# Delta-rule chunk inverse: the level products and corrections of blocks up to 64 as pairs of 64x64x64 products in the two diagonal tiles of the array

**Profiler page.** One profiled execution on the slowest core, in us unless ns is written; L12 is line 12 of the kernel. 1 busy time (PEld: TensorE's weight loads), 2 busy tenths in 40 slices (PEclk: granted clock), 3 DMA queues, 4 the chain that ended last, 5 costly groups with the idle time before them and its releaser, 6 DMA issues.

```text
span 2763.5 us, 35011 instructions
## 1 busy us (share of the span) xinstructions
PE 2589.7 (94%) x13073; PEld 1806.1 (65%) x13074; DVE 1337.4 (48%) x2462; ACT 667.0 (24%) x1266; POOL 485.1 (18%) x519
## 2 busy tenths in 40 slices
PE   6999987898899599999899999999999999999998
PEld 4686755676775233333588775788885784888873
DVE  2073763466345333333424772667752443676741
ACT  2102013142321233333322462221200122122100
POOL 2061610553651100000100062011001001011100
PEclk9999998999999799999999999999999999999999
DMA  9111132243353879999622000322220422222220
GB/s 368 62 43 46 46 138 91 77 168 123 112 205 141 310 248 312 309 309 313 224 76 76 16 1 1 107 92 77 91 84 23 133 83 77 77 92 91 70 84 31
DMA packets 203462, 347.36 MB, mean 126 GB/s; under 512 B 13650, under 2 KB 123778, under 8 KB 194114
## 3 DMA queue, kind: packets, MB, share of 16 engines
q1 hardware_dynamic: 191826, 314.85, 33.6%
q10 hardware_dynamic: 9200, 22.29, 2.5%
q0 software_dynamic: 2304, 8.39, 0.8%
HBM read 321.91 MB, written 23.59 MB: 125 GB/s over the span
## 4 chain that ended last, share of the span: by engine, by line
PE 86%; DMA 3%; issue 3%; DVE 3%; ACT 2%; POOL 1%; SPq 0%; ACTq 0%; POOLq 0%; DVEq 0%
PE ps L3181 19%; PE ps L730 8%; PE ps L2136 7%; PE ps L1775 6%; PE ps L3255 5%; PE ps L3238 5%; PE ps L2711 5%; PE ps L722 4%; PE ps L3519 3%; PE ps L2145 3%; PE ps L2868 2%; PE ps L1203 2%; PE ps L1217 2%; PE ps L802 2%; PE ps L421 2%
## 5 line engine op out<-in xcount | busy, mean ns | idle before, releaser
L3181 PE MATMUL ps<-mem 128*128 128x256 f32 x1408 | 316.7, 384 | 8.3 <-DVE mem L3337 8.3
L3181 PEld LDWEIGHTS ps<-mem 128*128 128x128 f32 x1408 | 271.2, 193 | 46.6 <-issue 8.7
L3181 PE MATMUL ps<-hT,mem 128*128 128x256 f32 x1056 | 235.4, 379 | 0.0
L2136 PE MATMUL ps<-mem,hT 128*64 (+1 forms) x496 | 224.7, 607 | 7.3 <-ACT hT L2244 5.9
L2138 PE MATMUL ps<-mem,hT 128*64 128x512 f32 x496 | 224.7, 607 | 0.0
L3181 PEld LDWEIGHTS ps<-hT,mem 128*128 128x128 f32 x1056 | 200.5, 190 | 27.2
L730 PE MATMUL ps<-hT,mem 128*128 128x512 f32 x384 | 172.1, 603 | 4.6 <-ACT mem L1342 2.0
L1775 PE MATMUL ps<-mem,hT 128*128 128x512 f32 x384 | 169.7, 598 | 4.6 <-ACT hT L1810 2.4
L2136 PEld LDWEIGHTS ps<-mem,hT 128*64 128x64 f32 x496 | 66.6, 139 | 140.1 <-issue 138.5
L3255 PE MATMUL ps<-mem 128*128 128x512 f32 x352 | 151.7, 592 | 0.0
L3411 POOL TENSOR_TENSOR mem<-mem 128x512 f32<-128x512 f32 x44 | 56.7, 1288 | 513.4 <-DVE mem L3368 513.4
(11 more groups left out here) (536 smaller groups left out, 4496.4 us busy)
## 6 DMA issues: line engine op xcount, KB each, us to landing
mem<-in_ada_w SPq DMA_DIRECT2D x48, 1024.0 KB, 5.0
mem<-in_ffn_w_up SPq DMA_DIRECT2D x44, 1024.0 KB, 5.1
mem<-in_w_gate SPq DMA_DIRECT2D x32, 1024.0 KB, 8.9
mem<-in_w_up SPq DMA_DIRECT2D x32, 1024.0 KB, 14.1
mem<-in_w_down SPq DMA_DIRECT2D x32, 1024.0 KB, 8.1
mem<-in_w_mod SPq DMA_DIRECT2D x24, 1024.0 KB, 5.0
mem<-in_w_in SPq DMA_DIRECT2D x18, 1024.0 KB, 7.4
mem<-in_attn_w_in SPq DMA_DIRECT2D x14, 1024.0 KB, 10.8
```

Of the source, the lines that this page charges most:

```text
L2136: pe.matmul(ps[0:HALF, GU_BANK, :], xg[:, 4 * c + k, :], weights(c, k), start=(c == 0 and k == 0), stop=(c == 1 and k == 3), tile_position ...
L3181: last = pe.matmul(ps[:, u % 8, 0:HTOK], a[:, k, :], b[:, k, :], start=(k == 0), stop=(k == KD // 2 - 1))
```

**Starting point.**

| what | value |
|---|---|
| median of three executions | 2773.74 us |
| the profiled execution, its own time | 2765.31 us |
| its span in the profile | 2763.5 us |
| mean granted clock of TensorE | 0.974 |
| PE busy, share of the span | 2589.7 us, 94% |
| DVE, ACT, POOL busy | 1337.4, 667.0, 485.1 us |
| chain that ended last: PE; L1203; L1217 | 86%; 2%; 2% |
| pass 0: first product of level 1 to first of level 6 | 532.03 to 622.07 us |
| pass 1: the same | 705.63 to 782.34 us |

**Task.**

```python
DN_HEADS, DN_HEAD_DIM, DN_CHUNK, SEQ, CTX_LEN = 4, 128, 64, 512, 256
def gated_delta_chunk_scan(q, k, v, beta, log_a, s0):      # run in two directions
    ...
    kk = jnp.einsum('bhntd,bhnsd->bhnts', kn, kn).astype(jnp.float32)
    a_mat = jnp.where(strict, bn[..., :, None] * kk * decay, 0.0) + jnp.eye(DN_CHUNK)
    rhs = jnp.concatenate([kn * (bn * jnp.exp(cum))[..., None], vn * bn[..., None]], axis=-1)
    sol = lax.linalg.triangular_solve(a_mat, rhs, left_side=True, lower=True, unit_diagonal=True)
    ...
    state, o = lax.scan(step, s0, xs)
```

**Modification.** For levels 1 to 5, each 128x128x128 product of `products` and `corrections` becomes two products of 64x64x64, one on partitions and columns 0 to 63 in the array's tile at (0, 0), one on 64 to 127 in the tile at (64, 64). The off-diagonal quarters of the two PSUM banks are no longer written. VectorE subtracts the two diagonal halves with one instruction each instead of one for the whole tile. Masks, ScalarE's copies, the transposes and level 6 stay.

```diff
@@ products(u)
                 for a in range(4):
                     if u < NC * (LEVELS - 1):
-                        last = pe.matmul(ps[:, u % 2, a * P:(a + 1) * P], al[u % 2][:, a, :], XI[:, c, a, :], start=True, stop=True)
+                        for half, x in HALVES:
+                            last = pe.matmul(ps[half, u % 2, a * P:(a + 1) * P][:, half], al[u % 2][half, a, half], XI[half, c, a, half],
+                                             start=True, stop=True, tile_position=(x, x))
@@ corrections(u)
                 for a in range(4):
                     if u < NC * (LEVELS - 1):
-                        last = pe.matmul(ps[:, 4 + u % 2, a * P:(a + 1) * P], m[:, a, :], XT[:, c, a, :], start=True, stop=True)
+                        for half, x in HALVES:
+                            last = pe.matmul(ps[half, 4 + u % 2, a * P:(a + 1) * P][:, half], m[half, a, half], XT[half, c, a, half],
+                                             start=True, stop=True, tile_position=(x, x))
@@
+        HALVES = [(slice(0, 64), 0), (slice(64, P), 64)]
+
         def sides(d):
 
-            first, second = (slice(0, 64), 0), (slice(64, P), 64)
-            return (first, second) if d == 0 else (second, first)
+            return HALVES if d == 0 else HALVES[::-1]
@@ dve_dn
                 if l < LEVELS - 1:
-                    last = v.tensor_tensor(XT[:, c], XT[:, c], part, ALU.subtract)
+                    for half, _ in HALVES:
+                        x = XT[half, c, :, half]
+                        last = v.tensor_tensor(x, x, part[half, :, half], ALU.subtract)
```

**Forecast.** TensorE set the pace before; afterwards GpSimd's mask would bound pass 1 (27 us saved) and chiefly VectorE pass 0 (20 us saved). 2774 - 47 = 2727 us, a little less for the profiled execution: 2724 us, between 2706 and 2744.

**After the run.** Change in run time: -0.9%.

Four executions of the changed kernel took 2740.22, 2745.96, 2749.02 and 2749.96 us, median 2747.49 us, against a median of 2772.58 us before (four executions): the ratio is 0.991 (95% interval 0.9882 to 0.9938), about 25 us less. The forecast was 2724 us, between 2706 and 2744 us; the measured time lies 3.5 us above that range.

A forecast was written before the change was run, and what follows sets the result against it.

The forecast's parts named there:

- The product's cost: TensorE, levels 1 to 5: eight 64x64x64 products take 0.58 us if the two tiles don't overlap further, from level 6's 0.29.
- Pass 1: Levels 1 to 5 of pass 1: GpSimd's 1.42 us mask becomes the pace; about 50 us for 76.7, 27 us saved.
- at most 1.6 us, and perhaps 1.0 us: TensorE's step after the change: at most 2 x 0.58 + 0.44 = 1.6 us, perhaps 1.0, in place of 2.22.
- Pass 0: Levels 1 to 5 of pass 0: VectorE's 38 + 25 us, with SiLU about 70 us for 90.0; 20 us saved.
- The savings should reach the end: Whole kernel: the rest waits for this inverse, so both passes' 47 us should come off 2774 us, giving 2727.
- The way to a slower kernel: TensorE: a small product costs a full one's 0.11 us, adding 107 us, 2880 us in all; slower given 0.02.

**Why the forecast had twice the gain.**

**Main cause.** The smaller products did what they were made for: TensorE's step fell from 2.22 to 1.66 us and the kernel from 2772.58 to 2747.49 us, a ratio of 0.991 (0.9882 to 0.9938). The forecast added 27 us from pass 1 and 20 us from pass 0, 47 in all; measured were 17.0 and 8.3 us, and the stretch between the passes lost 4.1 us. In pass 0, where VectorE also runs a convolution, the pace went over to VectorE, whose convolution taps (the convolution's instructions, two a step) and GpSimd's masks slow each other: with the masks cut to an eighth and nothing else changed, pass 0 fell from 81.7 to 73.1 us and a tap from 0.93 to 0.70 us; with the taps moved out of the steps, the steps took 72.2 us and a mask 0.73 in place of 0.91 us. In pass 1 the pace stayed with TensorE, whose step is longer than the mask that the forecast took for the pace.

**The product's cost: right.** The forecast took 0.29 us for four small products from level 6 and doubled it for eight: 0.58 us. Measured were 0.51 us for products and 0.57 us for corrections, so the two tiles gained little from each other, as assumed.

**Pass 1: the pacing engine was wrong.** The forecast let GpSimd's 1.42 us mask set the step and came to about 50 us in place of 76.7. It had TensorE's step at "at most 1.6 us, and perhaps 1.0 us" just before, and without a reason went on with the end at which GpSimd is the slower one. TensorE's step is 1.66 us, so its own modulation slices (seven of 1.0 us, and 1.0 us of their sums) come on top of 30 x 1.66 = 50 us, and two steps at the start ran at the lower clock: 59.7 us. With GpSimd's masks cut to an eighth the pass still took 59.5 us; with the transposes made as small products too, the step fell to 1.40 us and the pass to 56.4 us. Part of the step was not in the sum: after the small products the transposes hold TensorE 0.58 us, not 0.44, with a stop of 0.17 us in the weight loads behind them. That the sum of 1.6 us came so near to 1.66 is in part luck, as the two groups of small products took 0.08 us less than it had. The Trainium skill, in "TensorEngine Tiling (Array Packing)" under Key Properties, says that a change of the tiling mode drains the engine. The trace agrees, with those 0.14 us more, and with groups of 0.47 us once all three kept one tiling; that it is a drain no run here shows.

**Pass 0: the right engine, a term mis-sized.** The forecast added VectorE's taps at their old length, 38 us, to 25 us of subtractions and 7 us of waits: 70 us in place of 90.0. Subtractions took 0.84 us a step, as estimated. The taps of the pass took 46.2 us in all their forms, against 36.9 before, for a tap beside a mask takes longer: with the taps moved out of the steps, four of 128x448 that met masks took a mean of 1.14 us, and eight with GpSimd idle 0.68. That they meet more often now fits GpSimd's wait for products, which went from 40.2 to 26.5 us. VectorE was busy for 69.4 us of the pass, where the forecast had 63, and stood for 12.3 us, where it had 7: together the 81.7 us measured. Even without the hindrance 70 us was out of reach: with the masks cut to an eighth TensorE no longer waited for VectorE, and with its slices and the waits for ScalarE still needed 73.1 us. VectorE's queue was the pace: with one whole-tile subtraction of 0.68 us in place of two of 0.42, the pass took 75.2 us. The Trainium skill, in "SBUF — State Buffer" under Who interferes with whom, says that a VectorE instruction with two SBUF inputs contends with a GpSimd instruction that reads SBUF, and that one with at most one SBUF input does not, outside the modes in which it uses two ports. The trace agrees: the taps, with two, slowed; the subtraction, with one input in SBUF and one in PSUM, took 418 ns in pass 0 and in pass 1 alike. Each convolution's first tap has a single SBUF input, and those four slowed as well (0.54 to 0.72 us the two of 128x512, 0.35 to 0.66 us the two of 128x256); which mode they ran in no run shows.

**"The savings should reach the end": not all did.** The stretch between the passes lost 4.1 us. Busy time of level 6 of pass 0, before, after, and with the transposes made small too:

```profile
622.07:631.64 9.57, 6.65 (x117) 5.47 (x113) 6.35 (x17) 5.83 (x15) 7.75 (x17) 0.97 0.33 111
```

```profile
611.80:623.72 11.92, 8.41 (x124) 6.77 (x121) 8.99 (x21) 5.82 (x15) 7.54 (x17) 0.66 0.26 91
```

```profile
612.00:622.45 10.45, 6.69 (x149) 5.68 (x145) 8.44 (x20) 5.83 (x15) 7.88 (x17) 0.84 0.30 103
```

VectorE came to level 6 behind with its taps, TensorE waited 0.53 and 1.96 us for it, and ran from there to about 630 us at the lower of its two clocks, 1.2 GHz in place of 2.4: the granted clock is 0.66 in this stretch (0.97 before) and 0.87 in the 33.5 us of scan behind it (0.95 before, 31.75 us). The length of the whole stretch follows the clock granted in it from run to run: 87.7 us at 0.89 here, 84.7 at 0.94 with the transposes made small, 84.5 at 0.95 with one subtraction, 83.6 at 0.96 before the change, 80.1 at 0.99 with the masks cut, where level 6's masks are short as well. That the clock fell because of the waits for VectorE is read only from their order in the trace, and it isn't shown. With the transposes made small TensorE waited as long for VectorE at level 6 (2.01 us), and its clock fell there too, but for a shorter time (0.84 over level 6, 0.95 over the scan); with one subtraction it waited there for GpSimd in place of VectorE, and the clock fell as well. So the 4.1 us are a cost of this execution's clock, and whether the change always brings them is open.

**The way to a slower kernel** that the forecast named, a small product that costs as much as a full one, did not come: sixteen small instructions took 0.51 us, not 1.78.

**What to carry to other kernels.**

When the pacing engine is made faster, add up the next engines as they run once they overlap, not as they run while one of them waits: look for a stretch of the same trace in which two of them already meet, and take the slowed length from it. The sign was in the trace before: the same mask took a mean of 819 ns in pass 0, beside the taps, and 728 ns in pass 1, without them. Where a step is put between 1.0 and 1.6 us and the next engine's 1.42 us lies in between, work out the sum at both ends before naming the pace. Count instructions too: the two halves of the subtraction have half the columns each, but two of 0.42 us take the place of one of 0.69 us, which matters as soon as that engine paces the stage.

**What the runs showed of the hardware.**

Sixteen float32 instructions of 64x64x64 in two diagonal tiles took 0.47 us when all of TensorE's step kept one tiling, 0.51 to 0.57 us when transposes of the whole array lay between, and eight of 128x128x128 took 0.89 us. A convolution tap on VectorE of 128x448 float32 took 0.68 us with GpSimd idle and a mean of 1.14 us beside GpSimd's masks. Masks of an eighth of the columns still took a mean of 421 ns in the pass with the taps and 257 ns in the one without them, so even short GpSimd instructions are held up there. And part of the gain was given back by TensorE's clock: at 616 us, after a wait of 1.96 us for VectorE, four transposes took 1.11 us in place of 0.66.
